# Input projection: decay and rate products each on half of the array's rows, norms and scales spread by transposes

## The chip, the cores and the metric

The kernel runs on one core of one Trainium2 chip. The time is device microseconds of one execution; three runs of the kernel before are shown with their median, and one more execution was taken with the hardware profiler. TensorE (PE in the rows) multiplies, VectorE (DVE), ScalarE (ACT) and GpSimd (POOL) do the elementwise work, SyncE (SP) issues the DMAs. PEld is TensorE's weight load, which overlaps its matmuls.

## The reference

One layer: a combined input projection feeds two groups of heads, RWKV-7 (a recurrent state with data-dependent decay) and MLA (causal softmax attention over compressed keys), whose outputs are projected, added to the input and normalised, and a squared-relu feed-forward layer follows. What the change touches, for 1024 tokens and 8 heads of 64:

```
h = x @ w_in                                             # 1024 x 2208 columns
hr = hr + (token_shift(hr) - hr) * shift_mu
r, k, v, xw, xa, xg = split(hr, [512, 512, 512, 64, 64, 128])
w_log = -softplus(-(decay_w0 + tanh(xw) @ decay_w2)) - 0.5
decay = exp(-exp(w_log))
a = sigmoid(iclr_a0 + xa @ iclr_a2)
kk = heads(k * k_k);  kk = kk / max(sqrt(sum(kk * kk, -1)), 1e-12)
k = k * (1 + (a - 1) * k_a)
y = wkv7_scan(r, decay, k, v, kk, a)
yn = (y - mean(y)) * rsqrt(var(y) + 64e-5) * lnx_g + lnx_b   # mean and variance over a head's 64
out = (yn + sum(r * k * r_k, -1) * v) * (sigmoid(xg) @ gate_g2)
```

The decay and the learning rate a come from two small products: 64 latent columns (xw, xa) by 512 outputs each. The key's norm and the output's scale are one number per token and head, which has to be spread over the head's 64 rows.

## The kernel before

Activations lie transposed in SBUF: columns of h on the 128 partitions, the 1024 tokens along the free dimension. The program is a row of blocks, one per stage, and all engines meet between two blocks. In a block each engine has its own instruction list, written out by hand, and semaphores hold it to the others; nothing is reordered by a planner.

**The input projection** (`input_projection`, 21 to 287 us) makes h as 20 slabs of 128 columns, in 10 trips of two slabs, j = 0 and 1. A slab is 48 matmuls of 128x128 by 128x512 (line 399): 8 tiles of the contraction, three products for the high and low parts of the float32 operands, two halves of the tokens. While TensorE makes the other slab, ScalarE evicts one (line 502), VectorE adds the shifted tokens to it (line 630) and splits the next weights (lines 129, 131), and SyncE loads the weights after those.

Between the slabs of trips 5 to 8 stands the work on the 4 tiles of 128 key columns (two heads each), c = 0 to 3, in this order on TensorE:

- before slab (n, 0): `lora(c)`, the decay product and the rate product of tile c, each [128 x 128] by [128 x 512] for two halves of the tokens. The moving operand is the slab T_WA of h, whose rows 0 to 63 are xw (after tanh) and rows 64 to 127 are xa. `w_lora` has two planes of 128 rows: plane 0 holds decay_w2 in rows 0 to 63 and zeros below, plane 1 holds zeros and iclr_a2 in rows 64 to 127. The results go to PSUM banks 4, 5 (decay, semaphore `z_mm`) and 6, 7 (rate, `a_mm`). ScalarE's sigmoids (lines 533, 535) read them.
- after slab (n, 0): `low_products(c - 1)` (line 450), 32 products of 64 rows by 64 columns that alternate between partitions 0 to 63 and 64 to 127 (`own`), and `spread_norm(c)`. For the spread GpSimd has written the inverse norms, tokens on the partitions and each repeated 64 times, into `wide` (line 806); eight matmuls with the identity as moving operand (line 1523) transpose its eight 128x128 tiles into banks 6 and 7, from where VectorE multiplies them into the keys (line 730).
- in the middle of a slab: `key_sums` (line 149), sums of squares of the keys that ScalarE squared (line 510).

`lora(c)` waits for what reads the banks of tile c - 1; `spread_norm(c)` for the rate and for GpSimd's widened norms. At the end of the block SyncE loads weights of the next stage (lines 310, 314, 354), ScalarE and VectorE split them.

**The output stage** (`mix_ffn`, from 636 us) does the same for the scale of the normalised output, for two halves of the tokens h and 4 tiles c: ScalarE widens the scales into `square` (line 2512), four matmuls with the identity (`spreading`, line 2288) transpose them, VectorE multiplies, adds and gates (lines 2699 to 2709), splits the result (line 2714) and the next weights (line 2683), and the output products (line 2252) take it up.

Of the kernel before, what the change touches and what calls it, by code (L numbers as in the profile page):

```python
# [24 lines left out]
P = 128  # L25
# [4 lines left out]
HALF = 512  # L30
# [8 lines left out]
T_R, T_K, T_V, T_WA, T_G, T_CQ, T_CKV, T_PE = 0, 4, 8, 12, 13, 14, 17, 19  # L39
# [137 lines left out]
def input_projection(nc, mem, k, t, x, w_in, positions):  # L177
# [9 lines left out]
    hT, cols, ident, ps = k.hT, k.cols, k.ident, k.ps  # L187
# [16 lines left out]
    square = mem.at("latent_square", 14, [P, QLT, S])  # L204
# [5 lines left out]
    w_lora = mem.at("w_lora", 70, [P, 2, RW])  # L210
    logw = mem.at("logw", 22, [P, NC_, CH])
    wide = mem.at("norm_wide", 22, [P, S])
# [13 lines left out]
    Z, A_, W, X = 4, 6, 6, 4  # L226
    SUM_BANK = (0, 0, 2, 2)
    pe32, sw32, rot64 = slice(64, 96), slice(96, 128), slice(64, 128)
    own = (slice(0, 64), slice(64, P))
# [16 lines left out]
    with ExitStack() as ctx:  # L246
# [17 lines left out]
        lora_in, tanh_done, z_mm, a_mm, logw_done, rate_done, key_rate, cum_done = sems(  # L264
            nc, ctx, "a_lora_in", "a_tanh", "a_z_mm", "a_a_mm", "a_logw", "a_rate", "a_key_rate", "a_cum")
# [100 lines left out]
        def _(pe):  # L366
            mm = nc.tensor.matmul
            pe.wait_ge(consts_in, 16)
            for g in range(2):
                for tt in range(4):  # L370
                    pe.wait_ge(x_in[4 * g + tt], 16)
                    for kt in range(KT):
                        if g and tt == 0:
                            pe.wait_ge(xlo_done, kt + 1)
                        last = nc.tensor.transpose(ps[:, kt, tt * P:(tt + 1) * P],
                                                   x_tok[:, 4 * g + tt, kt * P:(kt + 1) * P], ident[:])
# [45 lines left out]
            def lora(c):  # L422
                if c == 0:
                    pe.wait_ge(lora_in, 32)
                    pe.wait_ge(tanh_done, 1)
                    pe.wait_ge(rooted, 2)
                if c >= 1:
                    pe.wait_ge(logw_done, c)
                    pe.wait_ge(rate_done, c)
                    pe.wait_ge(kk_done, c)  # L430
                if c >= 2:
                    pe.wait_ge(low_ready, c - 1)
                for i, (bank, done) in enumerate(((Z, z_mm), (A_, a_mm))):
                    for b in range(2):
                        last = mm(ps[:, bank + b, :], w_lora[:, i, c * P:(c + 1) * P],
                                  hT[:, T_WA, b * HALF:(b + 1) * HALF], start=True, stop=True)
                    last.then_inc(done, 1)

            def spread_norm(c):
                pe.wait_ge(rate_done, c + 1)  # L440
# [13 lines left out]
            for n in range(TRIPS):  # L454
                c = n - FIRST_C
# [1063 lines left out]
def spread_stats(nc, outs, wide, ident):  # L1519

    for tt in range(TT):
        at = tt % 4 * P
        last = nc.tensor.matmul(outs[tt // 4][:, at:at + P], wide[:, tt * P:(tt + 1) * P], ident[:], start=True, stop=True)
    return last


# [406 lines left out]
def mix_ffn(nc, mem, k, t, out):  # L1933
# [3 lines left out]
    ps, x1, ident = k.ps, k.x1, k.ident  # L1937
# [13 lines left out]
    hT, cols, y_all, ones_block = k.hT, k.cols, k.outputs_from, k.ones_block  # L1951
    square = [mem.at(f"dev_square{j}", 86 + 2 * j, [P, HALF]) for j in range(2)]
# [4 lines left out]
    DOT_BANK, GATE_BANK, VAR_BANK = (4, 5), (6, 7), 6  # L1957
# [135 lines left out]
    with ExitStack() as ctx:  # L2093
# [151 lines left out]
        def _(pe):  # L2245
# [36 lines left out]
            def spreading(h, c):  # L2282
                pe.wait_ge(bonus, RT * (h + 1))
                if c >= 2:
                    pe.wait_ge(gn_done, RT * h + c - 1)
                pe.wait_ge(wide_done, RT * h + c + 1)
                for tt in range(4):
                    last = nc.tensor.matmul(ps[:, DOT_BANK[c % 2], tt * P:(tt + 1) * P], square[c % 2][:, tt * P:(tt + 1) * P],  # L2288
                                            ident[:], start=True, stop=True)
                last.then_inc(spread, 1)  # L2290

            def early(i):
# [73 lines left out]
            for c in range(RT):  # L2366
# [7 lines left out]
                for tt in range(2):  # L2374
                    last = products(tt, (c,))
# [83 lines left out]
            for q in range(LAST):  # L2459
                i, p = divmod(q, NP)  # L2460
# [3 lines left out]
                for j in range(2):  # L2464
                    for tt in range(4):
                        last = pair(q, j, tt)
                last.then_inc(step_mm, 1)
            for tt in range(4):
                for q in range(LAST, STEPS):
                    if tt == 0:  # L2470
                        pe.wait_ge(lo2, 2 * q + 2)
                    for j in range(2):
                        last = pair(q, j, tt)
# [712 lines left out]
```

## Time and profile before

| | |
|---|---|
| median of 3 runs | 1403.91 us (1402.62 to 1404.54) |
| span of the profiled execution | 1394.9 us |
| PE busy | 1347.0 us, 97% |
| DVE, POOL, ACT busy | 907.9, 499.4, 454.3 us |
| end of the input stage, next stage's first matmul | 287.28 us |

The span runs from the first to the last instruction; the runs are some 9 us longer than it. How to read the rows below. A timeline row has start (us from the span's start), length (us), engine, line of the kernel, operation, out<-in, shapes, and how many instructions are merged in it; in brackets how long the engine was idle before, and who ended that. A matmul's recorded length contains its way through the array, so neighbours overlap; starts tell the rate. A row of a line's instructions has the count, the shortest, median and longest length in ns, first and last start, and the shape. A row of a stretch has the stretch, its length, then busy us and count for PE, PEld, DVE, ACT and POOL, then the granted clock of TensorE (1.00 is 2.4 GHz, 0.50 is 1.2 GHz), the share of the DMA engines and GB/s. A row of the waits has us in total, times, and the longest. A row of the chain has start and length.

### The profile page before, as it was taken

The numbers are of one execution on the slowest core, as the hardware profiler recorded it, in microseconds if no ns is written. First come the engines' busy times: TensorE is split into PE (matmuls) and PEld (weight loads), VectorE is DVE, ScalarE is ACT, GpSimd is POOL, SyncE is SP. The second block draws the span as 40 slices with busy tenths as digits, with TensorE's granted clock in tenths as the row PEclk, the third lists the DMA queues.
The fourth block names the chain that finished last, engine by engine and source line by source line (L and its number), as shares of the span: only waits on it lengthen the run. The fifth ranks groups of instructions, "written<-read, shape, count | busy, mean of one in ns | idle before, by whom it ended". The sixth has DMA issues, their size and how long they took to land.

```text
span 1394.9 us, 23291 instructions
## 1 busy us (share of the span) xinstructions
PE 1347.0 (97%) x9836; PEld 1107.9 (79%) x9836; DVE 907.9 (65%) x995; ACT 454.3 (33%) x623; POOL 499.4 (36%) x310
## 2 busy tenths in 40 slices
PE   7999999998999979997999999999999999999997
PEld 6877888876777679996788878888888888888886
DVE  4547844364466534434668789877876796669877
ACT  2133543132434423323312432222222344333430
POOL 0000221141368300100037587866665364445030
PEclk9999999999999999999999999999999999999999
DMA  5111444578447962222222145443445987565662
GB/s 217 46 59 32 137 151 138 150 190 229 140 121 215 264 180 57 51 83 108 90 76 98 70 153 169 167 139 141 166 158 189 328 287 244 184 205 184 197 201 115
DMA packets 144714, 213.81 MB, mean 153 GB/s; under 512 B 79361, under 2 KB 82049, under 8 KB 143969
## 3 DMA queue, kind: packets, MB, share of 16 engines
q1 hardware_dynamic: 144320, 211.26, 47.6%
q8 instruction: 78, 1.28, 0.4%
q10 hardware_dynamic: 288, 1.05, 0.2%
q14 instruction: 28, 0.22, 0.1%
HBM read 137.75 MB, written 66.39 MB: 146 GB/s over the span
## 4 chain that ended last, share of the span: by engine, by line
PE 49%; DVE 2%; POOL 1%; issue 1%; ACT 0%; DVEq 0%; POOLq 0%; ACTq 0%
PE banks L2452 22%; PE banks L2340 17%; PE banks L2252 6%; PE banks L2328 2%; POOL tile_h L3027 1%; PE banks L2301 1%; POOL tile_s L3027 0%; DVE wout_lo L2683 0%; PE banks L2288 0%; DVE first_relu L2819 0%; PE banks L2279 0%; PE banks L2271 0%; PE banks L2263 0%; DVE y_all L2703 0%; DVE y_all L2699 0%
## 5 line engine op out<-in xcount | busy, mean ns | idle before, releaser
L2452 PE MATMUL banks<-stage_b_hi,stage_a_hi 128*128 128x512 f32 x448 | 174.3, 389 | 0.0
L2452 PE MATMUL banks<-stage_b_lo,stage_a_hi 128*128 128x512 f32 x448 | 174.3, 389 | 0.0
L2452 PE MATMUL banks<-stage_b_hi,stage_a_lo 128*128 128x512 f32 x448 | 174.3, 389 | 0.0
L2847 DVE TENSOR_TENSOR stage_a_lo<-stage_a_raw,stage_a_hi 128x1024 fp32r<-128x1024 f32 x56 | 98.2, 1753 | 35.0 <-ACT stage_a_hi L2613 35.0
L2452 PEld LDWEIGHTS banks<-stage_b_hi,stage_a_lo 128*128 128x128 f32 x448 | 84.1, 188 | 17.6
L2452 PEld LDWEIGHTS banks<-stage_b_hi,stage_a_hi 128*128 128x128 f32 x448 | 84.1, 188 | 17.4
L2452 PEld LDWEIGHTS banks<-stage_b_lo,stage_a_hi 128*128 128x128 f32 x448 | 84.1, 188 | 17.3
L2613 ACT ACTIVATE stage_a_hi<-stage_a_raw 128x1024 fp32r<-128x1024 f32 x56 | 59.4, 1061 | 116.6 <-DMA stage_b_raw<-in_w_ffn 94.0
L399 PE MATMUL banks<-xT_hi,win_hi 128*128 128x512 f32 x304 | 96.4, 398 | 0.0
L399 PE MATMUL banks<-xT_lo,win_hi 128*128 128x512 f32 x304 | 93.8, 389 | 0.0
L399 PE MATMUL banks<-xT_hi,win_lo 128*128 128x512 f32 x304 | 93.6, 389 | 0.0
L1373 DVE TENSOR_REDUCE row_max_parts<-banks 128x1 f32<-128x512 f32 (+1 forms) x96 | 50.1, 551 | 42.1 <-PE banks L1155 29.2
L1203 PE MATMUL banks<-probs,v_all 128*128 128x512 f32 (+3 forms) x192 | 74.8, 504 | 2.6 <-ACT probs L1302 2.6
L1302 ACT ACTIVATE probs<-banks 128x1024 f32<-128x1024 f32 (+3 forms) x64 | 41.4, 650 | 86.6 <-PE banks L1188 50.2
L806 POOL COPY norm_wide<-key_norm 128x1024 f32<-128x1024 f32 x4 | 5.1, 1264 | 179.5 <-DVE cum_tile L720 179.5
L399 PEld LDWEIGHTS banks<-xT_hi,win_hi 128*128 128x128 f32 x304 | 56.5, 188 | 13.3 <-issue 2.4
L399 PEld LDWEIGHTS banks<-xT_lo,win_hi 128*128 128x128 f32 x304 | 57.1, 188 | 12.0
L399 PEld LDWEIGHTS banks<-xT_hi,win_lo 128*128 128x128 f32 x304 | 57.1, 188 | 12.0
L3051 POOL TENSOR_TENSOR w_slots<-stage_b_raw,w_slots 128x1024 f32<-128x1024 f32 x16 | 47.1, 2952 | 51.8 <-DMA stage_b_raw<-in_w_ffn 51.8
L2998 POOL TENSOR_TENSOR x<-x,ln_gain 128x1024 f32<-128x1024 f32 x7 | 18.3, 2610 | 109.9 <-DMA ln_bias<-in_ln 107.5
L1911 POOL TENSOR_TENSOR k_undecayed<-hT,undecay 128x256 f32<-128x256 f32 x15 | 11.1, 743 | 126.5 <-ACT undecay L1773 126.5
L2850 DVE TENSOR_TENSOR stage_b_lo<-stage_b_raw,stage_b_hi 128x1024 fp32r<-128x1024 f32 x34 | 53.5, 1573 | 0.4
(415 smaller groups left out, 3619.4 us busy)
## 6 DMA issues: line engine op xcount, KB each, us to landing
stage_b_raw<-in_w_ffn SPq DMA_DIRECT2D x50, 512.0 KB, 5.0
stage_a_raw<-hid_s SPq DMA_DIRECT2D x32, 512.0 KB, 3.9
w_landed<-in_w_ffn SPq DMA_DIRECT2D x30, 512.0 KB, 4.9
hid_s<-tile_s SPq DMA_DIRECT2D x60, 256.0 KB, 4.3
stage_a_raw<-hid_h SPq DMA_DIRECT2D x24, 512.0 KB, 3.9
hid_h<-tile_h SPq DMA_DIRECT2D x42, 256.0 KB, 2.0
win_raw<-in_w_in SPq DMA_DIRECT2D x20, 512.0 KB, 3.5
x_tok<-in_x SPq DMA_DIRECT2D x8, 512.0 KB, 7.2
```

The lines of the kernel that those rows point to most:

```text
L399: last = mm(ps[:, 2 * j + b, :], w[j][:, kt, :], r[:, kt, b * HALF:(b + 1) * HALF], start=kt == 0 and i == 0, stop=kt == KT - 1 and i == 2)
L1203: last = mm(ps[:, O[b], lo - b * HALF:HALF], pair[:, 64 * (h % 2):64 * (h % 2) + P], probs[kt % 3][:, lo:(b + 1) * HALF], start=kt == 0, s ...
L1302: A_(probs[kt % 3][:, kt * P:S], flat(T[kt % 2])[:, kt * P:S], ACT.Exp, scale=SCALE)\
L1373: V.reduce_max(tops[:, n, qt:qt + 1], ps[:, b, 0:width], AX_X).then_inc(a_free[b], 1)
L2252: last = nc.tensor.matmul(ps[:, bank + b, :], a[:, kt % RT, tok], w[:, kt, b * HALF:(b + 1) * HALF], start=kt == W_ORDER[0] and n == 0, st ...
L2328: last = nc.tensor.matmul(ps[:, 2 * u + i, :], a[:, j, at], b, start=kt == 0 and n == 0, stop=kt == KT - 1 and n == 2)
L2340: last = nc.tensor.matmul(ps[:, bank_of(u, name), :], a[:, j, cut], b(kt), start=kt == 0 and n == 0, stop=kt == HK - 1 and n == 2)
L2452: last = nc.tensor.matmul(ps[:, bank, :], s[a][:, j, tok], s[b][:, j, :], start=p == 0 and j == 0 and n == 0, stop=p == NP - 1 and j == 1 ...
L2613: A(s["a_hi"][:], s["a_raw"][:], COPY).then_inc(hi2, 1)
L2847: V.tensor_tensor(s["a_lo"][:], s["a_raw"][:], s["a_hi"][:].bitcast(F32), ALU.subtract).then_inc(lo2, 1)
L2850: V.tensor_tensor(s["b_lo"][:], src, s["b_hi"][:].bitcast(F32), ALU.subtract).then_inc(lo2, 1)
L3051: G.tensor_tensor(dst, a, b, ALU.subtract).then_inc(combined, 1)
```

## The change

Two things. In `lora` each product takes only the 64 rows that hold its weights and its latent (rows 0 to 63 for the decay, 64 to 127 for the rate), and the loops are exchanged, so that a decay matmul and a rate matmul of the same token half follow each other; both semaphores are raised in the second token half. In `spread_stats` and `spreading` the matmul with the identity becomes a transpose by TensorE with the same operands.

```diff
-                for i, (bank, done) in enumerate(((Z, z_mm), (A_, a_mm))):
-                    for b in range(2):
-                        last = mm(ps[:, bank + b, :], w_lora[:, i, c * P:(c + 1) * P],
-                                  hT[:, T_WA, b * HALF:(b + 1) * HALF], start=True, stop=True)
-                    last.then_inc(done, 1)
+                for b in range(2):
+                    for i, (bank, done) in enumerate(((Z, z_mm), (A_, a_mm))):
+                        last = mm(ps[:, bank + b, :], w_lora[own[i], i, c * P:(c + 1) * P],
+                                  hT[own[i], T_WA, b * HALF:(b + 1) * HALF], start=True, stop=True)
+                        if b == 1:
+                            last.then_inc(done, 1)
...
-        last = nc.tensor.matmul(outs[tt // 4][:, at:at + P], wide[:, tt * P:(tt + 1) * P], ident[:], start=True, stop=True)
+        last = nc.tensor.transpose(outs[tt // 4][:, at:at + P], wide[:, tt * P:(tt + 1) * P], ident[:])
...
-                    last = nc.tensor.matmul(ps[:, DOT_BANK[c % 2], tt * P:(tt + 1) * P], square[c % 2][:, tt * P:(tt + 1) * P],
-                                            ident[:], start=True, stop=True)
+                    last = nc.tensor.transpose(ps[:, DOT_BANK[c % 2], tt * P:(tt + 1) * P],
+                                               square[c % 2][:, tt * P:(tt + 1) * P], ident[:])
```

## Rows read from the trace of the kernel before

**Rows 1.** The page, busy time of each engine over the span

```profile
PE 1347.0 (97%) x9836; PEld 1107.9 (79%) x9836; DVE 907.9 (65%) x995; ACT 454.3 (33%) x623; POOL 499.4 (36%) x310
```

**Rows 2.** Busy time by stretch: the part of the input stage that changes

```profile
135.00:287.00 152.00, 151.37 (x912) 121.77 (x910) 81.27 (x75) 57.75 (x54) 28.98 (x12) 1.00 0.46 143
```

**Rows 3.** Who waited for whom: TensorE, 130 to 290 us, the only entry

```profile
PE banks L1102 <- PEq L246: 0.9, 1, 0.9
```

**Rows 4.** Timeline at the end of the input stage: SyncE's late loads, VectorE's last split

```profile
269.46 2.42 SPq L310 DMA_DIRECT2D w_rot_raw<-in_w_uq  x3
...
285.76 1.22 DVE L758 TENSOR_TENSOR w_val_lo<-w_val_raw,w_val_hi 128x1024 fp32r<-128x1024 f32 x1 [3.72 <-ACT w_val_hi L611]
```

**Rows 5.** Instructions of single lines: decay and rate products, a spread, a transpose

```profile
L435 PE MATMUL banks<-hT,w_lora x32: 590/592/592, 135.2 to 229.2; 128*128 128x512 f32 x32
...
L1523 PE MATMUL banks<-ident,norm_wide x64: 270/275/377, 149.6 to 244.4; 128*128 128x128 f32 x64
...
L2301 PE MATMUL banks<-ident,x x64: 270/273/299, 751.3 to 786.3; 128*128 128x128 f32 x64
```

**Rows 6.** Timeline of TensorE: the products of tile 0, the slab after them

```profile
135.24 3.59 PE L435 MATMUL banks<-hT,w_lora 128*128 128x512 f32 x8
...
139.13 0.62 PE L399 MATMUL banks<-xT_lo,win_hi 128*128 128x512 f32 x2
```

**Rows 7.** Timeline of TensorE: products on halves of the rows, the spread behind them

```profile
182.14 2.08 PE L450 MATMUL banks<-kk_tile,beta_tile 64*64 64x64 f32 x64
184.16 2.05 PE L1523 MATMUL banks<-ident,norm_wide 128*128 128x128 f32 x16
185.96 0.70 PE L399 MATMUL banks<-xT_hi,win_hi 128*128 128x512 f32 x2
```

**Rows 8.** Timeline of TensorE: a spread and a block of transposes among ordinary matmuls

```profile
149.57 1.95 PE L1523 MATMUL banks<-ident,norm_wide 128*128 128x128 f32 x16
151.27 0.71 PE L399 MATMUL banks<-xT_hi,win_hi 128*128 128x512 f32 x2
...
751.26 1.91 PE L2301 MATMUL banks<-ident,x 128*128 128x128 f32 x16
752.93 0.71 PE L2252 MATMUL banks<-wout_hi,ym_hi 128*128 128x512 f32 x2
```

**Rows 9.** Timeline at the key sums of tiles 2 and 3: ScalarE, TensorE

```profile
172.07 2.19 ACT L510 ACTIVATE key_square<-hT,cols 128x1024 f32<-128x1024 f32 x2 [1.93 <-DVE latent_lo L701]
...
174.34 3.63 PE L149 MATMUL banks<-ones_block,key_square 128*128 128x2 f32 x32
```

**Rows 10.** Timeline of the output stage: VectorE and TensorE at the first half's spreads

```profile
662.52 0.75 DVE L2699 SCALAR_TENSOR_TENSOR y_all<-y_all,cols,banks 128x512 f32<-128x512 f32 x1 [0.96 <-PE banks L2288]
...
668.96 0.70 PE L2252 MATMUL banks<-wout_hi,yr_hi 128*128 128x512 f32 x2 [0.21 <-DVE wout_lo L2683]
...
673.75 0.75 DVE L2699 SCALAR_TENSOR_TENSOR y_all<-y_all,cols,banks 128x512 f32<-128x512 f32 x1 [0.91 <-PE banks L2288]
```

**Rows 11.** Who waited for whom: TensorE from 286 us to the end, first entry

```profile
PE banks L2252 <- DVE wout_lo L2683: 4.1, 5, 2.0
```

**Rows 12.** Timeline of TensorE: two of those five waits, the longest and the last

```profile
650.32 0.82 PE L2252 MATMUL banks<-wout_hi,ym_hi 128*128 128x512 f32 x2 [1.96 <-DVE wout_lo L2683]
...
677.96 0.70 PE L2252 MATMUL banks<-wout_hi,yr_hi 128*128 128x512 f32 x2 [0.63 <-DVE wout_lo L2683]
```

**Rows 13.** Busy time by stretch, with the granted clock, around waits and transposes

```profile
650.00:654.00 4.00, 3.68 (x10) 2.90 (x11) 0.86 (x2) 1.25 (x1) 0.00 (x0) 0.60 0.84 340
...
674.00:678.00 4.00, 3.37 (x14) 2.06 (x12) 3.86 (x6) 1.88 (x3) 0.00 (x0) 1.00 0.00 0
...
771.90:787.00 15.10, 15.07 (x83) 12.99 (x84) 8.15 (x11) 5.47 (x11) 8.01 (x6) 1.00 0.09 36
```

**Rows 14.** The chain that ended last: twelve output products, after two different waits

```profile
650.32 4.61 PE banks L2252 x12
...
657.70 3.03 PE banks L2252 x12
```

## The prediction

> **What bounds the kernel now.** First the page: TensorE is busy for 97% of the 1394.9 us span, so the question is whether it is ever the one that waits [rows 1]. Then the busy time by stretch: from 135 to 287 us, where the input projection makes its decay and rate products and its spreads, TensorE is busy 151.37 of 152.00 us at full clock, 1.00 of 2.4 GHz [rows 2]. Then the list of who waited for whom: in that stretch TensorE waits once, 0.9 us at the end of the stage [rows 3]. So a microsecond of TensorE work taken out there should be a microsecond of the span, unless another engine's chain is close behind. Last the chain of waits and the timelines of single blocks, for what each edited block costs and who stands near it.
>
> The end of the input stage hangs on another chain: SyncE issues late weight loads from 269.46 on, and the stage ends after VectorE has split the last of them, from 285.76 for 1.22 us [rows 4]. Those loads wait for the slab that TensorE finishes just before, and the last edited block starts its last record at 244.4 us [rows 5]; so that chain moves with TensorE.
>
> **Decay and rate products (line 435).** Each of the four calls has 4 matmuls, and the trace has two records for each: 32 records of 128 rows by 512 columns [rows 5]. One block of 8 starts at 135.24 and the third record behind it at 139.13, 3.89 us later. Two records of the ordinary stream take 0.45 us, so a record costs (3.89 - 0.45) / 8 = 0.43 us and a block 3.44 us [rows 6]. Half of the rows hold zeros of w_lora. After the change each matmul uses only the 64 rows that hold data, and two neighbours in program order use different halves and write different banks. Whether they then run at the same time is the main question. The trace of before has no product of 64 rows by 128 columns, so I bound it. The nearest row is line 450, 64 rows by 64 columns, alternating between the halves: 64 records from 182.14 to 184.16, that is 2.02 us [rows 7]. At the rate of line 435 a record of 64 columns streams for 0.43 x 64/512 = 0.054 us, so 64 in a row would need 3.4 us and 32 pairs 1.72 us. They do run in pairs. What is over is 2.02 - 1.72 = 0.30 us, and the spread block behind it lasts 1.80 us (184.16 to 185.96) where the one behind ordinary matmuls lasts 1.70 [rows 7, 8]: 0.4 us per block for entering, leaving and slower pairs. One end of the bound is full pairing with no such cost, 1.72 us a block; the other is no pairing at all plus 0.4, 3.84 us. I take pairing with the whole 0.4, because line 450 is the same engine, the same halves and the same stage: 4 x 0.43 + 0.4 = 2.12 us. A block then saves 1.32 us, four of them **5.3 us**.
>
> The decay half used to be finished first, and its semaphore now comes with the second pair. That is at about the same distance from the block's start (2 us against 1.7), and ScalarE has a table load or an older activation ahead of its sigmoid, so I cost it at nothing; without that cover it would be 0.3 us, and not on TensorE.
>
> **Spreads in the input projection (line 1523).** 32 products with the identity leave 64 records, again two each; line 2301, which already is a transpose of the same shape, leaves 64 records for its 64 instructions [rows 5]. Sixteen records take 1.70 us with a product and 1.67 us as transposes [rows 8], about 0.11 each. So 8 products (16 records) become 8 records: 16 x 0.111 - 8 x 0.109 = 0.90 us saved, four times **3.6 us**.
>
> **What comes late in their place.** The key sums at 174.34 need key squares that ScalarE makes from 172.07 to 174.26, behind the same slab that precedes the products of the second call [rows 9]. TensorE would come there 1.32 us sooner against that chain, at 173.02; the first of the two squares is out at about 173.17 and the second is needed 1.8 us later. Loss **0.2 us**. The other waits of the products and spreads (keys, masks, rates) are met before TensorE comes by more than the 1.3 us that it gains on them.
>
> **Spreads in the output stage (line 2288).** Eight calls of 4 products, 8 records each, save 0.45 us each by the same arithmetic. Not all of them count. In the first half the chain goes spread, then VectorE (which waits 0.96 us for the first spread and 0.91 us for the fourth), then TensorE [rows 10]. Spreads one and four shorten it in full. Two and three don't: VectorE is busy with the one before, and TensorE already waits 0.21 us for it at 668.96 [rows 10]. In the second half TensorE never waits (its waits on that line are five, and the last of them ends at 677.96) [rows 11, 12], so all four count. Six of eight: 6 x 0.455 = **2.7 us**.
>
> **Sum.** 5.3 + 3.6 - 0.2 + 2.7 = 11.4 us. The profiled span of 1394.9 would become 1383.5; the median of the runs, 1403.91, holds 9.0 us around the span that the change doesn't touch: 1403.91 - 11.4 = **1392.5 us**.
>
> **Rivals.**
> - *Passes in strict order.* A matmul here is two records. If both of the first half's must start before the other half may start, a block is a staircase: the second record of one half runs beside the first of the next, 5 steps in place of 4: 5 x 0.43 + 0.4 = 2.55 us, 0.89 saved, and no loss at the key sums. 3.6 + 3.6 + 2.7 = 9.9: 1394.0 us. Line 450 can't exclude it: over 64 records a staircase is as fast as pairs. The Trainium skill ("TensorE: Matmul & The Clock Gate", Part 3: Packing small matmuls) states that matmuls on different row groups overlap but start and end in program order. By that rule this rival is the forecast if the two records of a matmul stand side by side in the program, and the first one if they don't; the rows here don't show which half a record is of.
> - *No pairing in this shape.* Two products of 128 columns write the same partitions of PSUM at once; those of line 450 write different ones. If that keeps them apart, the blocks stay and pay 0.4: -1.6 + 3.6 + 2.7 = 4.7: 1399.2 us. If the transposes bring nothing it is 5.3 - 0.2 = 5.1, 1398.8 us; against that stand the rows of line 2301 [rows 5, 8].
> - *The clock falls.* At 650.32 TensorE has waited 1.96 us [rows 12], and the granted clock of 650 to 654 is 0.60 on average, so most of it at 1.2 GHz and the rest at 2.4 [rows 13]; 12 matmuls take 4.61 us there and 3.03 us at 657.70 [rows 14]. Around the wait of 0.63 us at 677.96 it stays at 1.00 [rows 12, 13]. At 668.96 the wait grows from 0.21 to 0.21 + 2 x 0.455 = 1.1 us, between the two. If the clock falls there, 1.6 us are lost: 1394.1 us. The Trainium skill (same page, Part 4: PE-mode transpose) says that transposes don't count as activity for the clock; by that rule the pause would look longer still. The one stretch of transposes among matmuls that I read, 771.9 to 787 us, has a clock of 1.00 [rows 13], but no pause of 1 us.
> - *Slower: every change of half empties the array.* If in the new shape the 0.4 us of a block is paid at each of the 32 records, the products grow by 12.8 us and eat the 6.1 us of the transposes: 1403.9 + 6.7 = 1410.6 us. It turns the sign from 0.19 us a record on. Against it: line 450 changes half 63 times in 2.02 us, 0.03 us a record [rows 7].
>
> **How the numbers follow.** Forecast 0.62; strict order 0.13; clock 0.08; no pairing or no gain from transposes 0.12; slower 0.03; the rest, several losses I don't see, 0.02. A measurement of this kernel can tell about 0.2% (2.8 us) from no change; every case but the last two is faster by more than that: faster 0.94, same 0.02, slower 0.04. The range: at its lower end the forecast without the 0.4 us per block (6.9 in place of 5.3, with some 0.3 more lost at the key sums), 1391.2, and 1.3 us for the scatter of the runs (1402.62 to 1404.54): 1389.9. At its upper end the strict order and the clock, 1394.1, with 0.5 us per block in place of 0.4 and the same scatter: 1396. Inside lie 0.83 of the cases, less what scatter takes.
>
> **What would show it.** Right: line 435 with records of 64*128, a block of about 2.1 us from its first start to the return of the ordinary stream; 32 records on line 1523 and 32 on line 2288, 0.109 us apart; TensorE's wait at the key sums about 0.2 us; the wait before the product at what is now 668.96 grown to about 1.1 us with the clock still at 1.00. Strict order would show as blocks of 2.5 us; no pairing as 3.8 us; a fallen clock as a window near 0.5 to 0.7 behind that wait. The prediction is wrong if the blocks shrink as said and the stage's end doesn't come 8.7 us sooner: then a chain of SyncE, ScalarE or VectorE that I took to move with TensorE is tied to something else.

## The result and the profile after

The changed kernel takes 1389.09 us (median of 15 runs, 1383.77 to 1394.70), the kernel before, measured beside it, 1401.03 us (15 runs, 1392.87 to 1406.40): a ratio of 0.9913, 95% interval 0.9899 to 0.9927, 11.9 us less. Two later measurements of the same kernel gave 0.9923 (0.9901 to 0.9946) and 0.9882 (0.9860 to 0.9904); over all three the median is 1388.09 (25 runs), and 58 runs of the kernel before, timed beside the experiments, have 1400.38: 12.3 us.

The forecast was 11.4 us less, 1392.5 us, with a range from 1389.9. So the difference came out nearly as worked out, and the time itself lies 0.8 us below the range. Both need an explanation: the edited blocks came out as forecast to a few hundredths of a microsecond, and what is left has other sources.

The page of the changed kernel: TensorE is busy for 6.0 us less and has 64 records fewer [rows 1].

```profile
PE 1341.0 (97%) x9772; PEld 1101.2 (79%) x9772; DVE 907.2 (65%) x995; ACT 454.4 (33%) x623; POOL 497.0 (36%) x310
```

The edited lines (count, shortest, median and longest length in ns, first and last start, shape): the products still have 32 records, now of 64 rows by 128 columns; the spreads have 32 in place of 64 [rows 5].

```profile
L435 PE MATMUL banks<-hT,w_lora x32: 589/589/693, 135.3 to 222.9; 64*128 64x512 f32 x32
```

```profile
L1524 PE MATMUL banks<-ident,norm_wide x32: 270/273/330, 148.2 to 237.4; 128*128 128x128 f32 x32
```

TensorE's timeline at the products of tile 0 and at the first spread, changed kernel:

```profile
135.00 0.39 PE L399 MATMUL banks<-xT_hi,win_lo 128*128 128x512 f32 x1
135.32 1.99 PE L435 MATMUL banks<-hT,w_lora 64*128 64x512 f32 x8
137.24 0.73 PE L399 MATMUL banks<-xT_hi,win_hi 128*128 128x512 f32 x2
137.81 0.62 PE L399 MATMUL banks<-xT_lo,win_hi 128*128 128x512 f32 x2
...
148.25 1.03 PE L1524 MATMUL banks<-ident,norm_wide 128*128 128x128 f32 x8
149.04 0.70 PE L399 MATMUL banks<-xT_hi,win_hi 128*128 128x512 f32 x2
```

The third record behind the products starts 137.81 - 135.32 = 2.49 us after the block, where it was 3.89 [rows 6]; the block itself starts 0.32 us behind the record ahead of it where the stream's step is 0.23. So a block saves 3.89 - 2.49 - 0.09 = 1.31 us. The trace gives all four blocks the same starts to 2 ns: four pairs, 7 ns apart inside a pair, 0.53, 0.43 and 0.43 us from pair to pair. The first spread lasts 149.04 - 148.25 = 0.79 us where it lasted 1.70 [rows 8]: 0.91 us saved. The other three stand behind the products of 64 rows and last 0.85 us where they lasted 1.81: 0.96 us each.

TensorE's timeline where it comes early, at the key sums and in the output stage, changed kernel:

```profile
171.16 3.70 PE L149 MATMUL banks<-ones_block,key_square 128*128 128x2 f32 x32 [0.17 <-ACT key_square L511]
```

```profile
664.13 0.60 PE L2289 MATMUL banks<-ident,dev_square 128*128 128x128 f32 x4
665.86 0.70 PE L2253 MATMUL banks<-wout_hi,yr_hi 128*128 128x512 f32 x2 [1.13 <-DVE wout_lo L2684]
...
674.39 0.70 PE L2253 MATMUL banks<-wout_hi,yr_hi 128*128 128x512 f32 x2 [0.62 <-DVE wout_lo L2684]
```

The brackets give the wait ahead of a row and what ended it. The wait at the key sums is new (0.17 us). The one at 665.86 is that of 668.96 [rows 10], grown from 0.21 to 1.13 us; the one at 674.39 stayed what it was at 677.96 [rows 12], 0.62 against 0.63 us. Busy time by stretch in the changed kernel, with the granted clock third from the end, behind the key sums and behind the wait of 1.13 us:

```profile
172.00:176.00 4.00, 4.00 (x32) 3.80 (x32) 1.71 (x1) 3.58 (x4) 1.04 (x1) 1.00 0.33 135
176.00:180.00 4.00, 4.00 (x12) 3.14 (x11) 0.00 (x0) 0.35 (x3) 0.00 (x0) 0.57 0.00 0
180.00:184.00 4.00, 4.00 (x77) 3.46 (x77) 2.10 (x3) 2.40 (x2) 0.00 (x0) 1.00 0.02 5
```

```profile
666.00:670.00 4.00, 4.00 (x19) 2.98 (x20) 3.55 (x5) 1.69 (x3) 0.00 (x0) 1.00 0.42 131
```

Behind the wait of 1.13 us the clock stays at 1.00. But it fell where I had not looked, at 176 to 180 us behind the key sums, to 0.57 on average (most of it at 1.2 GHz). There 12 records took the 4 us that hold 17 at full clock.

### The profile page after: what moved, and what is told of

It reads as the page before. It is cut to its first block, busy times and chain, and to the rows that moved or that the text cites. A ratio compares the mean times of both kernels' runs of the same rounds, so it can differ in the third digit from the quotient of the medians.

```text
span 1389.5 us, 23163 instructions
## 1 busy us (share of the span) xinstructions
PE 1341.0 (97%) x9772; PEld 1101.2 (79%) x9772; DVE 907.2 (65%) x995; ACT 454.4 (33%) x623; POOL 497.0 (36%) x310
## 4 chain that ended last, share of the span: by engine, by line
PE 49%; DVE 2%; POOL 1%; issue 1%; ACT 0%; DVEq 0%; POOLq 0%; ACTq 0%
PE banks L2453 22%; PE banks L2341 17%; PE banks L2253 6%; PE banks L2329 2%; POOL tile_h L3028 1%; PE banks L2302 1%; POOL tile_s L3028 0%; DVE wout_lo L2684 0%; DVE first_relu L2820 0%; PE banks L2280 0%; PE banks L2272 0%; PE banks L2264 0%; PE banks L2289 0%; DVE y_all L2704 0%; DVE y_all L2700 0%
```

## The experiments

**The parts one by one, and the kernel before again.** These four were timed in the same five rounds. One takes the products' change alone:

```diff
...
+                for b in range(2):
+                    for i, (bank, done) in enumerate(((Z, z_mm), (A_, a_mm))):
+                        last = mm(ps[:, bank + b, :], w_lora[own[i], i, c * P:(c + 1) * P],
+                                  hT[own[i], T_WA, b * HALF:(b + 1) * HALF], start=True, stop=True)
...
```

The next takes the transposes of the input stage alone (shown below), the third those of the output stage alone, and the fourth is the kernel before, unchanged.

```diff
-        last = nc.tensor.matmul(outs[tt // 4][:, at:at + P], wide[:, tt * P:(tt + 1) * P], ident[:], start=True, stop=True)
+        last = nc.tensor.transpose(outs[tt // 4][:, at:at + P], wide[:, tt * P:(tt + 1) * P], ident[:])
```

Expected of the kernel before:

> The kernel before, unchanged, once more with a trace. Theory 'the clock makes the scatter': the runs of one kernel differ by how much of the span TensorE is granted 1.2 in place of 2.4 GHz. Then the spans fall with the mean granted clock, by some 6 to 14 us for 0.01 of it (0.01 of 1395 us is 14 us of lost cycles), the falls of this trace stand partly at other places than those of the first trace of before, and the ratio is 1.000 within 0.002. Rival 'the scatter is the DMAs': spans vary by some 5 us at the same mean clock, and the stretches that differ between the two traces hold DMA waits.

Expected of the products alone:

> Only the decay and rate products on half of the rows, loops exchanged; both spreads stay matmuls. Theory 'pairing': four blocks of about 2.25 us to the return of the ordinary stream in place of 3.66, 1.32 us saved each, 5.3 us less what the key sums wait: -5.1 us, ratio 0.9964. Rival 'the median gain of 12 us is mostly the products (less load on the array, so a better clock)': -8 us or more, ratio 0.994 or less. Rival 'the products give little and the rest is transposes': -2 us, ratio 0.9986.

Expected of the input stage's transposes alone:

> Only the spreads of the input projection as transposes. Theory: 4 x 0.91 us = -3.6 us, ratio 0.9974, with the stage's end earlier by the same. Rival 'transposes do not count as activity and the clock falls behind them': the blocks shrink as said and the ratio is 0.999 to 1.001, with stretches at 1.2 GHz right behind line 1523.

Expected of the output stage's transposes alone:

> Only the spreads of the output stage as transposes. Theory 'six of eight count': -2.7 us, ratio 0.9981; TensorE's wait before the product that used to start at 668.96 grows from 0.2 to about 1.1 us. Rival 'all eight count': -3.6 us with that wait unchanged. Rival 'the longer wait lets the clock fall': -1 us, ratio 0.9993, a stretch at 1.2 GHz behind that wait.

Measured, against 1400.44 us (29 runs): kernel before 1402.39, ratio 1.0013 (0.9994 to 1.0031); products 1394.27, 0.9949 (0.9927 to 0.9971); input transposes 1394.00, 0.9947 (0.9928 to 0.9966); output transposes 1398.13, 0.9984 (0.9964 to 1.0004). The products are worth 6 to 7 us (forecast 5.1 with the key sums) and the output transposes 2.2 us (forecast 2.7, not to be told from it or from nothing). The input transposes gave 7.4 us by the ratio where 3.6 were forecast, and 3.6 lies outside the interval (4.8 to 10.1 us).

The traces answer the rivals. With the input transposes alone the spreads start at 149.45, 184.70, 212.99 and 241.27 us, and the only low clock between 130 and 290 us is at 177.0 to 180.4 us: the clock falls behind none of them. With the output transposes alone the wait that was 0.21 us is 1.13, and the clock behind it is 1.00; so six of the eight spreads count, not all, and that wait doesn't bring the clock down:

```profile
676.34 0.70 PE L2252 MATMUL banks<-wout_hi,yr_hi 128*128 128x512 f32 x2 [1.13 <-DVE wout_lo L2683]
```

The single executions can't be laid side by side without care. The two profiles of the kernel before, the same code, end at 1394.9 and 1400.7 us. The clock accounts for more than that: the second one stands 20 us longer at 1.2 GHz, which is 10 us of lost clock. One of its low stretches lies at the key sums, where the first one has none [rows 2]. Busy time around the key sums in the second, granted clock 0.66:

```profile
175.00:185.00 10.00, 10.00 (x47) 8.67 (x47) 1.61 (x1) 3.87 (x5) 1.04 (x1) 0.66 0.13 52
```

So the fall behind the key sums is not a thing of the change alone. A straight line through all runs whose clock is on record (70 of the kernel before, 25 of the changed one and those of the variants) of the span against the lost clock, (1 - granted clock) x span, has a slope of 0.83 +- 0.07 us per us, and leaves 1.4 us of scatter. With the clock's part taken out that way the parts come to -5.9 +- 0.9 us (products), -6.5 +- 1.0 (input transposes), -3.3 +- 0.9 (output transposes, which now excludes zero), and the whole change to -12.9 +- 0.6 (95% intervals). The input transposes stand out here too.

The same can be done stage by stage in the profiles, by taking half of each stretch at 1.2 GHz off. From the first product of line 435 to the next stage's first product it is then 152.0 to 152.8 us in the five profiles with the old input stage, 147.4 with the products alone, 148.4 with the input transposes alone, and 143.4 to 143.8 in the eight with both. From the first output product (line 2252) to the first transpose of line 2301 it is 106.9 to 107.6 us in the six with the old spreads and 104.2 to 104.8 in the nine with the transposed ones. So in the two edited stages the parts give 5.1, 4.0 and 2.8 us (forecast 5.1, 3.6 and 2.7), and what the input transposes give beyond 4.0 us lies outside their stage.

**Where a part of the input transposes' surplus is: the second stage.** Stage by stage, one stretch differs by kernel and in no other way: from the first product of line 1155 after a wait of 0.54 us (365.90 us in the kernel before) to the product on line 1203 after a wait of 0.69 us (483.90 us). The clock is 1.00 there in all profiles. It lasts 117.6 to 118.0 us in every kernel with the old input spreads and 116.7 to 116.8 us in every one with the new ones (one run with the new spreads aside, made below to test this: 118.0). None of its instructions is edited. The list of who waited for whom names the difference: TensorE's first entry from 362 to 384 us of the kernel before is this, and in the same part of the changed kernel (362 to 376 us) the list is empty.

```profile
PE banks L1155 <- issue: 1.1, 1, 1.1
```

"issue" is a wait to which the profile gives no releaser. The other engines' timelines give one. ScalarE before it, kernel before and changed kernel (start, length, in brackets the idle time and what ended it):

```profile
380.95 1.02 ACT L1268 ACTIVATE stage_hi<-banks 128x1024 fp32r<-128x1024 f32 x1 [3.89 <-DMA kn_d<-stage_lo]
381.87 0.91 ACT L1302 ACTIVATE probs<-banks 128x896 f32<-128x896 f32 x1
```

```profile
372.88 1.03 ACT L1269 ACTIVATE stage_hi<-banks 128x1024 fp32r<-128x1024 f32 x1 [2.68 <-DMA kn_d<-stage_lo]
373.81 0.91 ACT L1303 ACTIVATE probs<-banks 128x896 f32<-128x896 f32 x1
```

In both TensorE goes on 0.55 us after ScalarE's second row ends; ScalarE waits for a transfer, 1.2 us longer in the kernel before. That transfer is issued by SyncE. Its issues, kernel before, then changed:

```profile
374.05 0.60 SPq L1059 DMA_DIRECT2D ym_hi<-att_hi  x1
374.69 1.81 SPq L1059 DMA_DIRECT2D ym_lo<-att_lo  x1
376.60 0.53 SPq L983 DMA_DIRECT2D kn_d<-stage_hi  x1
377.17 0.45 SPq L983 DMA_DIRECT2D kn_d<-stage_lo  x1
```

```profile
367.21 0.60 SPq L1060 DMA_DIRECT2D ym_hi<-att_hi  x1
367.85 0.60 SPq L1060 DMA_DIRECT2D ym_lo<-att_lo  x1
368.55 0.54 SPq L984 DMA_DIRECT2D kn_d<-stage_hi  x1
369.13 0.46 SPq L984 DMA_DIRECT2D kn_d<-stage_lo  x1
...
376.05 0.59 SPq L998 DMA_DIRECT2D q_hi<-rope_d  x1
376.68 1.14 SPq L998 DMA_DIRECT2D k_hi<-kn_d  x1
```

One issue takes 1.81 us in place of 0.60 and holds the next up. What happens at its time is seen in the DMA queues from 374.6 to 375.0 us of the kernel before: one packet of a queue of the kind "instruction" (16 KB; the whole execution has 78 on that queue, the changed kernel 77).

```profile
q8 instruction: 1, 0.02, 21.7%
```

In the changed kernel no such packet falls on those issues; the one in question comes at 376.25 us, and it is the issue at 376.68 that takes 1.14 us, which nobody waits for. The theory from this: 16 KB blocks of TensorE's instructions are fetched while it runs, a fetch holds up an issue of SyncE by about 1.2 us, and the 64 instructions that the transposed spreads take off TensorE's queue (32 records, 32 weight loads) moved one fetch off a place where it cost 1.1 us. Three runs put it to the test.

First, 32 waits on a semaphore long reached, behind the last product of the input stage of the kernel before:

```diff
+            for _ in range(32):
+                pe.wait_ge(consts_in, 16)
```

> The kernel before with 32 more instructions on TensorE's queue: waits on a semaphore that is long reached, put behind its last product of the input stage, where it waits for the end of the stage for 0.9 us anyway. No work is changed. Theory: the wait of TensorE before line 1155 near 383 us (1.12 us in the first profile, 0.78 in the second) comes from SyncE's issue on line 1059 near 374.7 us, which takes 1.81 and 1.45 us instead of 0.60 because a 16 KB block of TensorE's instructions is fetched just then (queue 8, kind instruction, 0.05 and 0.15 us behind the issue's start). With 32 more instructions the fetch comes some 4 us sooner against the work, that issue takes 0.60 us, and TensorE's wait there falls under 0.6 us. Rival: the issue is slow for its own sake; then it takes 1.4 to 1.8 us again and the wait stays at 0.8 to 1.1 us. The span itself is no measure: it differs by 13 us between executions of one kernel.

Measured: the 32 waits became 16 instructions. The fetch started 0.03 us behind the same issue, which took 1.87 us, and TensorE waited 1.19 us. It did not move.

Then 64 instructions by products of one column, once in the changed kernel and once in the kernel before:

```diff
+            for _ in range(16):
+                mm(ps[0:1, 0, 0:1], ident[:, 0:1], ident[:, 0:1], start=True, stop=True)
```

> The changed kernel with 64 more instructions on TensorE's queue: 16 products of one column behind its last product of the input stage (two records each, and as many weight loads), where it waits for the end of the stage for 1.1 us anyway. They give back the 64 instructions that the four transposed spreads of that stage took off the queue; nothing reads what they write. Theory: the wait of TensorE near 383 us (0.67 to 1.19 us in the five kernels with the old spreads, not there in the five with the new ones) hangs on how many instructions stand ahead of it, since a block of them is fetched just when SyncE issues the last transfer of line 1060. Then the fetch stands 8.8 to 9.0 us behind the start of the first product of line 1156 after its wait of some 0.54 us, that issue takes 1.4 to 1.9 us in place of 0.60, and TensorE waits 0.7 to 1.2 us before line 1156, some 17 us behind that start. Rival: the wait went for another reason than the count, as the stage's earlier start against the loads; then the issue takes 0.60 us and the wait stays away.

> The kernel before with the same 64 more instructions (16 products of one column behind the last product of the input stage). The pad of 16 semaphore waits moved the fetch by nothing that counts: it started 0.03 us behind the same issue. Theory: with 64 the block's end comes some 32 products (8 us) sooner against the work, so that the fetch near 374.7 us goes to near 366 to 368 us, where SyncE issues nothing; the fourth issue of line 1059 takes 0.60 us, and TensorE's wait of 0.67 to 1.19 us before line 1155 is gone or under 0.6. Rival: fetch and issue are bound to each other in another way than by the count; then the wait of 0.7 to 1.2 us is there again.

Measured. The changed kernel with the 64 instructions given back, SyncE, then TensorE:

```profile
366.74 1.85 SPq L1062 DMA_DIRECT2D ym_lo<-att_lo  x1
368.69 0.53 SPq L986 DMA_DIRECT2D kn_d<-stage_hi  x1
```

```profile
375.41 0.70 PE L1158 MATMUL banks<-k_hi,q_hi 96*128 96x512 f32 x2 [1.18 <-issue]
```

The issue takes 1.85 us, the fetch stands 8.81 us behind the first product after the wait (expected 8.8 to 9.0), and the wait is back with 1.18 us, though every edit of the change is in place. That is the theory's result, and it shows that the wait came back with the instructions alone, and does not hang on the transposes' shorter work. The kernel before with 64 more:

```profile
374.03 1.52 SPq L1061 DMA_DIRECT2D ym_lo<-att_lo  x1
375.65 0.53 SPq L985 DMA_DIRECT2D kn_d<-stage_hi  x1
```

```profile
382.39 0.70 PE L1157 MATMUL banks<-k_hi,q_hi 96*128 96x512 f32 x2 [0.86 <-issue]
```

This one went to the rival: fetch at 8.80 us, issue 1.52 us, wait 0.86 us, as without them. So the place is not simply moved by the count. Against the work, taking 64 away moves the fetch by 8.4 us, and adding 16 or 64 moves it by nothing. One reading fits all four counts: TensorE's queue runs ahead of the array and stops at waits, so that all block ends between the same two waits are fetched at the same time. In the trace the queue passes three waits 7.2 to 7.4 us behind the first product, one more at 10.6 us without delay, and stands at the next from 11.5 us on, to 16.1 us in the changed kernel; the fetches at 8.8 and 17.2 us come 1.4 and 1.1 us after it went past the last of the three and past the long one. I did not try that reading by itself.

**The order of the loops.** The changed kernel with the decay products first and the rate products behind them, on their halves (the semaphores follow, not shown):

```diff
-                for b in range(2):
-                    for i, (bank, done) in enumerate(((Z, z_mm), (A_, a_mm))):
+                for i, (bank, done) in enumerate(((Z, z_mm), (A_, a_mm))):
+                    for b in range(2):
...
```

> The changed kernel with the two loops of the decay and rate products in the old order: both decay products (rows 0 to 63), then both rate products (rows 64 to 127). Nothing is left out; every product still uses 64 rows. If TensorE takes the records in program order and overlaps only neighbours of different halves, a block has 7 steps in place of 4: 7 x 0.43 + 0.4 = 3.4 us from its first start to the return of the ordinary stream in place of 2.25, and the four blocks give back 4 x 1.2 = 4.8 us: ratio to the kernel before 0.995. If each half has a queue of its own, the order does not matter: blocks of 2.25 us, ratio 0.991.

```profile
135.08 1.99 PE L435 MATMUL banks<-hT,w_lora 64*128 64x512 f32 x8
137.00 0.73 PE L399 MATMUL banks<-xT_hi,win_hi 128*128 128x512 f32 x2
137.57 0.62 PE L399 MATMUL banks<-xT_lo,win_hi 128*128 128x512 f32 x2
```

The third record comes after 2.49 us again. The records stand in pairs 13 to 14 ns apart in place of 7, and that is all. The record that raises `z_mm`, the last of the decay products, is in the fourth pair with the one that raises `a_mm` (136.470 and 136.483 us): so that pair is one record of each half. Time 1387.21 us, ratio 0.9903 (0.9877 to 0.9929). So the exchange of the loops brings nothing; the halves alone do it, and the records of one half don't wait for those of the other that stand ahead of them in the program. My own expectation of 3.4 us is wrong.

**The key sums, and the changed kernel again.** Two kernels move the key sums, so that TensorE comes to them later: one apart (tile 2's behind the sixth contraction tile of the slab, tile 3's behind the seventh), one both behind the sixth. The edits, in this order:

```diff
-                    slab(n, 0, 5, key_sums((2, 3), 1, 6))
+                    slab(n, 0, 6, key_sums((2,), 1, 6), key_sums((3,), 1, 6))
...
-                    slab(n, 0, 5, key_sums((2, 3), 1, 6))
+                    slab(n, 0, 6, key_sums((2, 3), 1, 6))
```

> The changed kernel once more, timed in the same rounds as the others and profiled a second time. Both theories on the gain (11.4 us from the single blocks, or some 12 us with 1 us from a wait in the second stage) expect a median of 1387 to 1391 us, 11 to 13 us below the kernel before. On the places of the falls of the clock: if they belong to the kernel, the low stretches of the first profile (176 to 180, 316 to 324, 496 to 504, 612 to 618, 632 to 642, 646 to 652, 654 to 658 us) come back at the same places and in the same amounts; if they differ from execution to execution, several are missing or longer, and the span moves by about 0.9 us for each us of lost clock. On the waits without a releaser: the one near 383 us of the kernel before stays away in this profile too (it hangs on the order of instructions); the one near 613 us, 2.54 us in the first profile, comes at the same record of TensorE.

> The changed kernel with the key sums of columns 2 and 3 taken apart: one behind the product of tile 6 of the slab, the other behind tile 7, in place of both behind tile 5. Nothing is left out. My theory: the wait of 0.17 us at the key sums (0.33 us with what is late behind it) goes, since TensorE comes 1.4 us later; and the clock, which fell to 0.55 to 0.60 at 176 to 180 us behind 32 short products in a row, stays at 1.00 between 170 and 200 us, so that the input stage ends 1.9 us sooner than in the changed kernel (278.6 in place of 280.5 us) and the median is 0.3 to 2 us lower. Rival: the falls are not tied to the run of short products; then the clock falls near there all the same or elsewhere, and only the 0.33 us are gained, which cannot be measured.

> The changed kernel with both key sums, 32 short products in a row, behind tile 6 of the slab in place of tile 5. Nothing is left out. It tells apart why the kernel with the sums taken apart kept its clock at 170 to 185 us and was 3 us faster than the changed kernel in the same rounds. If the wait of 0.17 us ahead of the sums brings the clock down, it goes here too: clock 1.00, the input stage ends at 278.7 to 279.2 us. If the long run of short products does, the clock falls here as it did in the first and second profile of the changed kernel (0.55 to 0.60 for about 4 us), and the stage ends at 280.2 to 280.6 us (282 where it falls twice). The median is 1385 to 1387 us by the first, 1387 to 1390 by the second.

Measured: changed kernel 1389.21 us, 0.9923; apart, in the same rounds, 1386.23 us, 0.9898 (0.9879 to 0.9917); both later, in other rounds, 1385.02, 0.9895 (0.9863 to 0.9926). Neither waits at the key sums, and in both the clock stays at 1.00 from 172 to 184 us; the next stage starts at 278.92 and 278.86 us against 280.50 and 280.29 in two profiles of the changed kernel. As the intervals overlap, the changed kernel and the one with both later were timed once more, in the same rounds:

> The changed kernel a third time, in the same rounds as the next one, to price the place of the key sums by itself. If the fall of the clock at 174 to 182 us belongs to no kernel, it is there or not by chance (it was in one of four profiles of the kernel before, and in two of the three with the changed kernel's input stage). Expected: 1386 to 1390 us, ratio to the kernel before 0.991 to 0.992.

> The kernel with both key sums behind tile 6 once more, against the changed kernel in the same rounds. If the later key sums are worth 2 us or more (by keeping the clock up behind them and by 0.3 us of waits), the median lies 2 to 4 us under that of the changed kernel and the input stage ends at 278.6 to 279.2 us with the clock at 1.00 from 172 to 184 us. If the first difference was scatter, the medians lie within 1.5 us of each other, or the clock falls behind the key sums here too.

Measured: changed kernel 1385.11 us, 0.9882 (0.9860 to 0.9904); both later 1385.20 us, 0.9885 (0.9865 to 0.9905). No difference. Yet the profiles kept to their pattern: the clock fell behind the key sums in the changed kernel (0.60 and 0.55 in 172 to 176 and 176 to 180 us, next stage at 282.12 us) and not in the other (279.67 us). And it can stay up in the changed kernel's input stage as well, as in the run with 64 instructions given back (busy time by stretch, then the next stage's first product):

```profile
176.00:180.00 4.00, 4.00 (x57) 3.24 (x57) 0.05 (x1) 1.22 (x3) 0.00 (x0) 1.00 0.00 0
```

```profile
278.75 0.47 PE L1105 MATMUL banks<-w_val_hi,latent_hi 128*128 128x512 f32 x1 [0.30 <-PEq L246]
```

Counted over the profiles: with the old input stage or a part of the change the clock fell there in 4 of 7, with the whole change and the key sums in their place in 4 of 5, with the key sums later in 0 of 3. That the early arrival makes the fall likelier is a guess on few profiles. That putting the key sums later is worth time is not shown: apart was worth 3.0 us in one set of rounds, both later -0.1 in another.

## Why the prediction was right in the difference and wrong in the time

- **Products.** Forecast 1.32 us a block with pairing and 0.4 us for entering, leaving and slower pairs; measured 1.31. The 0.4 was bounded from line 450 [rows 7], and it holds: four steps of 0.43 would be 1.72 us and the block costs 2.49 - 0.45 + 0.09 = 2.13. Strict order (2.55), no pairing (3.84) and the array emptied at each change of half are out. The later semaphore of the decay half cost nothing, as taken: ScalarE's first sigmoid starts at 138.82 us where it started at 138.83. The Trainium skill ("TensorE: Matmul & The Clock Gate", Part 3: Packing small matmuls) says that matmuls on different row groups start and end in program order; by that rule the run with the halves in turn would have longer blocks, and the starts in its trace, with the third record again at 2.49 us, disagree.
- **Input spreads.** Forecast 0.90 us each; measured 0.91 for the first and 0.96 for each of the others, 3.8 us in place of 3.6.
- **Key sums.** Forecast 0.2 us; the wait is 0.17 us. Right as a wait. The fall of the clock behind it was not in the sum; it came in the kernel before as well.
- **End of the input stage.** Forecast 8.7 us sooner; in the first profile 287.28 - 280.50 = 6.8 (the next stage's first product, last line below). With the clock at 1.00 all the way (the run with the 64 instructions given back) it is 287.28 - 278.75 = 8.5. The chain of late weight loads and VectorE's split moved along: the split ends at 280.20 (278.97 + 1.23) where it ended at 286.98 [rows 4]. So the step was right, and what lacks in that profile is the fall, 12 records in 4 us.

```profile
278.97 1.23 DVE L759 TENSOR_TENSOR w_val_lo<-w_val_raw,w_val_hi 128x1024 fp32r<-128x1024 f32 x1 [3.90 <-ACT w_val_hi L612]
...
280.50 0.47 PE L1103 MATMUL banks<-w_val_hi,latent_hi 128*128 128x512 f32 x1 [1.10 <-PEq L246]
```

- **Output spreads.** Forecast six of eight, 2.7 us, with a wait of about 1.1 us at what was 668.96 and full clock behind it: 1.13 us and 1.00. From there to the last of those waits it is 674.39 - 665.86 = 8.53 us where it was 677.96 - 668.96 = 9.00: one spread, as forecast for the fourth. As a time of its own the part was 2.2 us with an interval that holds zero, 3.3 +- 0.9 with the clock's part taken out, and 2.8 us in the stage itself.
- **What I missed in the difference.** A wait of 1.1 us in the second stage, in which no instruction changed, went away with the 64 instructions. 11.4 + 1.04 (the stretch's 117.8 us against 116.8) is 12.4, and the medians give 12.3. That doesn't settle the parts: the input transposes alone gave 6.5 +- 1.0 us with the clock's part taken out where 4.0 + 1.0 = 5.0 are seen in the two stages, and the three parts, timed on one chip, add to 15.7 where the whole, timed on others too, is 12.9. The rest stays open. The profiles show where runs of the same code differ most at equal clock: from the product on line 1203 to the last of line 1732, the end of the second stage and the scan, it is 137.0 to 140.5 us in the six profiles with the old input spreads and 136.6 to 139.9 in the nine with the new ones.
- **The step that failed is the base.** I took the median of three runs, 1403.91, and said that 9.0 us lie around the span, which the change doesn't touch. What lies around it is 1.8 us: in all 147 runs with a span on record, 14 profiled ones among them, the run is 1.7 to 1.9 us longer than the span. The 9.0 were 1.8 us and 7.2 us of scatter, since the profiled execution was one of the shorter ones (1394.9 + 1.8 = 1396.7, an estimate). The three runs are the first of the 15 beside the changed kernel, whose median is 1401.03: of the 3.4 us between the forecast and the measured time 2.9 are the base and 0.5 the difference. The median of 58 other runs is 1400.4, 3.5 us below the base; from there the same sum gives 1389.0.
- **The range.** It took 1.3 us for scatter from three runs that lie within 1.9 us. Runs of the kernel before lie within 13.7 us (1392.87 to 1406.57), so that a median of three can be off by several us. The range should have been wider by that at both ends.

## What to carry to other kernels

Take products that use half of the rows on their own halves: here the pairs ran at the same time in both orders of the loops, at the price of some 0.4 us per block. A float32 product of a 128x128 tile with the identity was two records where a transpose was one. And before a sum is set on a median of a few runs, lay the profiled execution's span beside it: a gap between them that no row explains is scatter of the runs, and belongs into the range.

## What the runs showed of the hardware

**TensorE's instructions come in 16 KB blocks, and their fetch can be seen.** Besides the issue of SyncE that it holds up, there are TensorE's own waits of the kind "issue" in the scan stage. Changed kernel (2.54 us), kernel before (1.90 us), and the one with the key sums apart (0.25 us):

```profile
613.25 0.36 PE L1670 MATMUL banks<-u,bk_tok 64*64 64x64 f32 x1 [2.54 <-issue]
```

```profile
618.54 0.21 PE L1717 MATMUL banks<-eye,k_undecayed 64*64 64x64 f32 x1 [1.90 <-issue]
```

```profile
607.87 0.21 PE L1672 MATMUL banks<-u,bk_tok 64*64 64x64 f32 x1 [0.25 <-issue]
```

The lines differ, but counted from the start of the program it is the same place in TensorE's instructions, behind number 12225, in all kernels but the kernel before with 64 more. A first such wait, 1.1 to 2.6 us near 510 to 523 us, stands in the same kernels behind number 5825, 6400 = 25 x 256 instructions ahead. In the kernel with 64 more the two stand on other lines, behind 6081 and 12481 (1.25 and 0.89 us): one block of 256 further. And all 38 waits of TensorE's matmuls of this kind, of 0.15 us or more, from 480 to 645 us in the 15 profiles stand behind number 5825 or a multiple of 256 from it. TensorE goes on 2.2 to 2.9 us after a fetch's packet starts in 36 of them, 3.0 and 3.9 us in two. The Trainium skill ("Runtime: NRT & Kernel Launch", Instruction fetch mechanics) has the size, blocks of 16 KiB or 256 instructions on a queue of the engine's own, and calls the cost of crossing a block's end mostly hidden. The traces agree on the size (16 KB a packet, 77 or 78 for TensorE's 19,900 instructions) and not on the cost: two waits of 0.25 to 2.9 us here, and 1.1 us by way of SyncE. That the fetch is the cause of these two waits is read from the numbers and times; no run took it away, and why these two blocks come late and others don't stays open.

**The clock's falls differ between executions of one kernel.** They stand near the same places (14 to 22, 172 to 186, 314 to 336, 488 to 528, 612 to 685 us, and at the program's end), and each may be there or not: leaving out the end, TensorE stood at 1.2 GHz for about 21 us in one profile of the kernel before and 41 us in the next. The block of twelve products at 646.08 takes 4.57 us in the changed kernel and that at 665.86 takes 2.99, on the chain that ended last (start, length):

```profile
646.08 4.57 PE banks L2253 x12
...
665.86 2.99 PE banks L2253 x12
```

Each us of lost clock is 0.83 us of span, and over the 70 runs of the kernel before the granted clock accounts for 85% of the variance of the time.
